# A rescaling of h moved behind a sparse attention, and its tail steps reordered

### What is the reference?

```python
x = first_block(...)                      # ends with: return rms_norm(h, g_final)
h = concatenate([meta, x])                # second_block, 272 tokens
for i in range(DEPTH):
    hn = rms_norm_2(h, attn_norm[i])
    h = h + dsa_attention(hn, ...)        # i = 0; fox_attention for i = 1
    h = h + sq_relu_mlp(rms_norm_2(h, mlp_norm[i]), ...)

# dsa_attention, per query: score, keep 64 keys, softmax over them
q, k, v, qi, ki, wi = split(hn @ w_in)
score = einsum('qh,qhs->qs', wi, relu(einsum('qhd,sd->qhs', qi, ki)))
_, idx = lax.top_k(where(causal, score, -inf), 64)
p = softmax(q . k[idx] * scale);  o = p . v[idx];  return o @ w_out
```

### Which lines change?

The eight `x2_dve` leave units 2 to 5: four go to steps 8 and 9 of the attention, and four into `resid_dve` of `out2`, each ahead of the sum that needs it (`scaled=4`). The transposition of the first tail group goes ahead of the loop, the tail's values go behind the transposition of a step, and ScalarE's and VectorE's tail steps move accordingly. The split of unit `out2` + 3 goes from step 8 to step 2. In `tail_values_pe` the 12 matmuls of a half are ordered by head, then by key tile.

```diff
--- before.py
+++ after.py
@@ -496,7 +496,7 @@
             if norm is not None:
                 norm_rstd(act, link, norm, cols)
 
-        def resid_dve(dve, name, kc, cols, norm, gname, ahead=0, banks=None):
+        def resid_dve(dve, name, kc, cols, norm, gname, ahead=0, banks=None, scaled=None):
             per = -(-kc // DC)
             for m in range(DC):
                 for u in range(per):
@@ -505,6 +505,10 @@
                     if m > 0 and u == 0 and gname is not None:
                         norm_dve(dve, norm, m - 1, cols, gname)
                 b = BSTART[name] + m
+                if scaled is not None:
+                    if m >= scaled:
+                        x2_dve(dve, m)
+                    dve.wait_ge(x2_done, m + 1)
                 dve.wait_ge(w_used, START[name] + (m + 1) * per)
                 src = bank[b % 4 if banks is None else banks[m]]
                 dve.tensor_tensor(h[:, m, cols], src[:, 0:width(cols)], h[:, m, cols],
@@ -1853,11 +1857,10 @@
             scores(0)
             first(19)
             scores(1)
+            tail_turn_pe(pe, 0)
             for s in range(1, 9):
                 if s >= 2:
                     pair_values_pe(pe, a, s - 2)
-                if s in (2, 6):
-                    tail_values_pe(pe, s // 4)
                 if s < 7:
                     scores(s + 1)
                 if s == 7:
@@ -1867,10 +1870,14 @@
                 if s == 1:
                     pe.wait_ge(y_rstd, RFIRST["dq"] + 8)
                 pair_turn_pe(pe, a, s - 1)
-                if s in (1, 5):
-                    tail_turn_pe(pe, s // 4)
+                if s == 1:
+                    tail_values_pe(pe, 0)
                 if s == 3:
                     tail_scores_pe(pe, 1)
+                if s == 5:
+                    tail_turn_pe(pe, 1)
+                if s == 6:
+                    tail_values_pe(pe, 1)
             part(0, (4, 5))
             part(1, (4, 5))
             part(2, (0, 1, 2, 3, 4, 5), first=True)
@@ -1977,18 +1984,22 @@
             for s in range(10):
                 if s < 8:
                     pair_biased_exp_act(act, a, s)
+                if s >= 2:
+                    out_hi(act, a, s - 2)
+                if s == 0:
+                    tail_copy_act(act, 0)
+                if 1 <= s <= 8:
+                    pair_turned_act(act, a, s - 1)
+                if s == 1:
+                    tail_out_act(act, 0)
+                if s == 2:
+                    split_hi(act, At(START["out2"] + AHEAD))
                 if s == 4:
                     tail_exp_act(act, 1)
-                if s >= 2:
-                    out_hi(act, a, s - 2)
-                if s in (2, 6):
-                    tail_out_act(act, s // 4)
-                if 1 <= s <= 8:
-                    pair_turned_act(act, a, s - 1)
-                if s in (1, 5):
-                    tail_copy_act(act, s // 4)
-                if s == 8:
-                    split_hi(act, At(START["out2"] + AHEAD))
+                if s == 5:
+                    tail_copy_act(act, 1)
+                if s == 6:
+                    tail_out_act(act, 1)
 
         def dsa_dve(dve, link):
             n0, b0 = START["ki"], BSTART["ki"]
@@ -2079,9 +2090,6 @@
                     normed(i - 1)
                 if i >= 2 and DSA[i - 2][0] != "dk":
                     second(i - 2)
-                if 2 <= i < 6:
-                    x2_dve(dve, 2 * (i - 2))
-                    x2_dve(dve, 2 * (i - 2) + 1)
                 if i == 18:
                     tail_queries(0)
                 if 6 <= i < 10:
@@ -2101,22 +2109,26 @@
                     for i in (2 * s, 2 * s + 1):
                         biased_max_dve(dve, a, i)
                 if s == 0:
+                    tail_norm_dve(dve, link, 0)
                     second(18)
                     second(19)
                 if s == 4:
                     tail_max_dve(dve, 1)
+                if s == 5:
+                    tail_norm_dve(dve, link, 1)
                 if 1 <= s <= 8:
                     pair_scale_dve(dve, link, a, s - 1)
-                if s in (1, 5):
-                    tail_norm_dve(dve, link, s // 4)
                 if s >= 2:
                     out_lo(dve, a, s - 2)
-                if s in (3, 7):
-                    tail_lo_dve(dve, s // 4)
                 if s == 2:
+                    tail_lo_dve(dve, 0)
                     tail_queries(1)
-                if s == 8:
                     split_lo(dve, At(START["out2"] + AHEAD))
+                if s == 7:
+                    tail_lo_dve(dve, 1)
+                if s >= 8:
+                    x2_dve(dve, 2 * s - 16)
+                    x2_dve(dve, 2 * s - 15)
 
         def dsa_rope(i):
             name, j = DSA[i]
@@ -2209,11 +2221,10 @@
         def tail_values_pe(pe, t):
             o = bank[1][:, 384:512]
             pe.wait_ge(t_pts, 2 * (t + 1))
-            for half_t in range(2):
-                for tile, rows, par in ((0, P, 0), (0, P, 1), (1, P, 0), (1, P, 1), (2, META, 0), (2, META, 1)):
-                    r = 2 * half_t + par
-                    g = 2 * t + half_t
-                    dst = o[64 * par:64 * par + 64, 32 * half_t:32 * half_t + 32]
+            for r in range(4):
+                g, par = 2 * t + r // 2, r % 2
+                dst = o[64 * par:64 * par + 64, 32 * (r // 2):32 * (r // 2) + 32]
+                for tile, rows in ((0, P), (1, P), (2, META)):
                     c = V0 + (g // 2) * 384 + tile * 128 + 64 * (g % 2)
                     mm = pe.matmul(dst, scr[0:rows, c:c + 64], tprobT[0:rows, 128 * tile + 32 * r:128 * tile + 32 * r + 32],
                                    start=tile == 0, stop=tile == 2, skip_group_check=True)
@@ -2437,8 +2448,7 @@
             resid_dve(dve, "dn1", FC1, FIRST, 4, "final")
             between_dve(dve)
             dsa_dve(dve, link)
-            dve.wait_ge(x2_done, DC)
-            resid_dve(dve, "out2", DC, WHOLE, 5, "mlp0", ahead=1, banks=OUT_BANKS["out2"])
+            resid_dve(dve, "out2", DC, WHOLE, 5, "mlp0", ahead=1, banks=OUT_BANKS["out2"], scaled=4)
             sqrelu_dve(dve, "up2", WHOLE, 5, 2 * FC1)
             resid_dve(dve, "dn2", FC2, WHOLE, 6, "kvn")
             forget_unit_dve(dve)
```

### What did one profiled run look like?

How to read it: one execution, slowest core, us unless ns; L and a number is a source line. 1 busy time by engine, 2 the same in 40 slices (tenths; PEclk the granted TensorE clock), 3 DMA queues, 4 the chain that set the end, 5 groups by cost and what they waited for, 6 DMA issues and landing times.

```text
span 1303.7 us, 28509 instructions
## 1 busy us (share of the span) xinstructions
PE 1267.7 (97%) x10353; PEld 1220.8 (94%) x10353; DVE 808.9 (62%) x1422; ACT 738.3 (57%) x1375; POOL 375.8 (29%) x416
## 2 busy tenths in 40 slices
PE   5999999999999999999999899999999999999999
PEld 5988999999988999999979589999999888999999
DVE  4686755556576655557689875555556665755544
ACT  5565766654455566665556764444436676544333
POOL 2011344421000144431234117771000320577200
PEclk9999999999999999999999899999999999999999
DMA  6632555566654455566445135556555443555665
GB/s 231 186 124 87 176 185 188 188 200 208 205 177 154 146 183 187 191 194 208 154 157 173 49 100 166 173 175 187 171 176 174 152 142 95 191 181 190 195 184 158
DMA packets 65990, 220.28 MB, mean 169 GB/s; under 512 B 9056, under 2 KB 13296, under 8 KB 65776
## 3 DMA queue, kind: packets, MB, share of 16 engines
q1 hardware_dynamic: 63568, 212.50, 51.4%
q10 hardware_dynamic: 2336, 6.58, 1.5%
HBM read 215.61 MB, written 1.08 MB: 166 GB/s over the span
## 4 chain that ended last, share of the span: by engine, by line
PE 84%; DVE 10%; ACT 3%; issue 1%; POOL 1%; DMA 1%; SPq 0%; ACTq 0%; DVEq 0%; POOLq 0%
PE bank L339 25%; PE bank L341 25%; PE bank L340 25%; DVE wlo L323 4%; DVE ulo L407 2%; PE bank L924 1%; PE bank L909 1%; ACT whi L318 1%; PE bank L906 1%; DVE h L510 1%; PE bank L1158 1%; ACT prob L962 1%; DVE scratch L2170 1%; DMA h<-xT 1%; PE bank L832 1%
## 5 line engine op out<-in xcount | busy, mean ns | idle before, releaser
L323 DVE TENSOR_TENSOR wlo<-raw,whi 128x1024 fp32r<-128x1024 f32 (+1 forms) x394 | 481.9, 1223 | 176.1 <-ACT whi L318 175.5
L339 PE MATMUL bank<-uhi,whi 128*128 128x256 f32 (+1 forms) x1848 | 533.3, 289 | 16.7 <-DVE wlo L323 14.0
L341 PE MATMUL bank<-uhi,wlo 128*128 128x256 f32 (+1 forms) x1848 | 525.0, 284 | 0.0
L340 PE MATMUL bank<-ulo,whi 128*128 128x256 f32 (+1 forms) x1848 | 524.4, 284 | 0.0
L318 ACT ACTIVATE whi<-raw 128x1024 fp32r<-128x1024 f32 (+1 forms) x394 | 410.6, 1045 | 182.7 <-PE bank L341 175.6
L339 PEld LDWEIGHTS bank<-uhi,whi 128*128 128x128 f32 x1848 | 349.9, 189 | 25.5 <-issue 20.6
L341 PEld LDWEIGHTS bank<-uhi,wlo 128*128 128x128 f32 x1848 | 350.2, 189 | 0.0
L340 PEld LDWEIGHTS bank<-ulo,whi 128*128 128x128 f32 x1848 | 348.8, 189 | 0.6
L339 PE MATMUL bank<-ahi,whi 128*128 128x256 f32 (+1 forms) x1176 | 334.9, 285 | 0.0
L341 PE MATMUL bank<-ahi,wlo 128*128 128x256 f32 (+1 forms) x1176 | 332.9, 283 | 0.0
L340 PE MATMUL bank<-alo,whi 128*128 128x256 f32 (+1 forms) x1176 | 332.6, 283 | 0.0
(11 more groups left out here) (288 smaller groups left out, 1247.5 us busy)
## 6 DMA issues: line engine op xcount, KB each, us to landing
raw<-stream SPq DMA_DIRECT2D x394, 512.0 KB, 4.1
scratch<-decay ACTq DMA_DIRECT2D x8, 416.0 KB, 3.6
scratch<-relh ACTq DMA_DIRECT2D x8, 384.0 KB, 3.4
scratch<-scratch SPq DMA_DIRECT2D x68, 34.0 KB, 2.5
constants<-consts SPq DMA_DIRECT2D x1, 1296.0 KB, 11.5
h<-xT SPq DMA_DIRECT2D x4, 256.0 KB, 5.9
out<-h SPq DMA_DIRECT2D x8, 128.0 KB, 3.8
h<-metaT SPq DMA_DIRECT2D x1, 64.0 KB, 11.1
```

The source lines that it names most:

```text
L323: dve.tensor_tensor(wlo[:, s, 0:w], raw[:, s, 0:w], whi[:, s, 0:w].bitcast(F32), ALU.subtract).then_inc(w_lo, 1)
L339: pe.matmul(dst, hi, a, start=first and i == 0, stop=False)
L340: pe.matmul(dst, hi, b, start=False, stop=False)
L341: mm = pe.matmul(dst, lo, a, start=False, stop=last and i == chunks - 1)
```

### What were the times without the change?

| | before |
|---|---|
| median of 3 runs | 1305.55 us (1302.54 to 1305.56) |
| profiled execution, own time | 1305.56 us |
| its span in the profile | 1303.7 us |
| TensorE matmul busy | 1267.7 us, 97% |
| VectorE busy | 808.9 us, 62% |
| ScalarE busy | 738.3 us, 57% |
| GpSimd busy | 375.8 us, 29% |
| chain that ended last | PE 84%, DVE 10%, ACT 3% |

### Did it help?

The edit cost 0.67% of the run time.

The changed kernel takes 1313.36 us (median of 4 runs, 1312.15 to 1315.43) against 1305.45 us of the kernel before (4 runs): ratio 1.0067, 95% interval 1.0048 to 1.0088. It is slower by about 8 us. In the profiled executions the spans are 1312.1 and 1303.7 us, 8.4 us apart, and what follows divides those 8.4 us.

What follows compares the result with a forecast made beforehand. TensorE was taken to bound almost the whole kernel, with the change acting on the exceptions. Minus 1.5, minus 1.7 and plus 2.3 summed to about minus 1 us: 1304.5 us, expected range 1300.5 to 1309.

Steps and rivals of the forecast that it cites:

- The moved split: Attention: the moved split of a weight unit falls where VectorE is busy 6.19 of 10 us, so it is free.
- The tail's matmuls: Attention: the first tail's 24 small matmuls, 1.90 us at the low clock, fill TensorE's wait for the copies of the probabilities.
- The new places as such: Attention: the first tail's matmuls and their second half, moved behind the transposes into TensorE's waits, gain 1.7 us.
- Four rescalings in the output projection: Output projection: TensorE waits without slack for VectorE's last correction; four rescalings of 0.564 us lose 2.3 us.
- The only way to a slower kernel that the prediction named: Output projection rescalings take 992 ns each, 4 us, and the attention gives nothing back: 1309.5 us; slower overall had chance 0.20.
- The lighter VectorE at the start of the input projection: Eight rescalings, 4.5 us, leave VectorE; its waits right behind absorb most, and 1.5 us of TensorE's idle time goes.
- The clock as the attention begins: TensorE's gap from 724 to 730 us rests on the unchanged top-k and first softmax, so the clock falls as before.

### Why was the prediction wrong?

The forecast was no measurable change, 1304.5 us in a range of 1300.5 to 1309; measured were 1313.36 us, 0.67% slower. The main cause is that the split of a weight unit was put into a step where VectorE must wait for ScalarE in the middle of the softmax chain: 4.24 us in the attention. The second is a new order of 24 small matmuls: 2.47 us there. The third, four rescalings in the output projection, was foreseen: 2.05 us. The attention is measured here from the first transposition of the head pairs' probabilities to the seventh pair's, each time in one profiled execution; by the medians of all executions the first two are closer, 3.5 and 4.0 us for the split and 3.3 and 3.8 for the order.

**The moved split was called free, since VectorE was busy only 6.19 of the 10 us there.** This step failed, and it is the largest. VectorE had the time, but it runs its instructions in order, and this one waits for ScalarE's half, which stands behind the copies of the transposed probabilities. VectorE idled 2.51 us in front of the split, did it at 739.95, and began the row maxima of the fourth pair at 741.09, 3.66 us behind the second pair's first transposition instead of 1.07; the scaling behind them came late too, and TensorE waited 2.40 us for it. With the split put back alone the kernel took 1309.87 us, 3.5 us less. With the old matmul order in both, the stretch from the first pair's transposition to the seventh's took 29.16 us with the early split and 24.92 without: 4.24 us. With only VectorE's half put back, TensorE's wait was gone, while ScalarE's half stayed early. The Trainium skill, in "Trainium Architecture — The Big Picture", section "Inside one NeuronCore", says that each engine has its own instruction stream and program counter and meets the others only through semaphores. The trace agrees, as the 2.51 us of idle time in front of the split show.

**The tail's matmuls were priced at 1.90 us and counted as a gain when moved.** This step failed too: the prediction looked at their place and put their new order at nothing. Before, neighbours wrote different halves of the 128 output partitions; in the changed order three in a row add into the same 64. Each one lasts as long as before (median 266 ns in the changed kernel, 267 with the old order put back at the same place), but the 24 took 3.73 us instead of 1.93 at the 1.2 GHz clock and 2.37 instead of 1.25 at 2.4 GHz, so what was lost is their overlap. With the order put back alone the kernel took 1310.07 us, 3.3 us less; in the attention, with the split put back in both, 27.39 us became 24.92, which is 2.47 us. What the totals show beyond that lies outside the attention, where the granted clock fell in some executions and not in others; whether the order has a part in it is not shown. The Trainium skill, in "TensorE: Matmul & The Clock Gate", section "Part 3: Packing small matmuls — row/col tiling", says that small matmuls whose outputs start at different partitions fall into different column groups of the array and run concurrently. The trace agrees: neighbours in different halves start within 0.01 us of each other, and neighbours in one half never less than 0.10 us apart at 1.2 GHz. That makes 1.25 of the 1.80 us, and 0.67 of the 1.12 at 2.4 GHz. The other 0.55 and 0.45 us come from changes between key tiles of 128 rows and the meta tile of 16: behind such a change the next matmul starts 0.22 us after the last one and not 0.11 (0.15 and not 0.06 at 2.4 GHz), and the new order has 7 of them in a group where the old one has 3. Adding into the same sum as the neighbour costs nothing of its own: an order that alternates between two sums in one half has the same 0.11 us between starts, and took 3.18 and 1.92 us with its 3 changes.

**The new places as such were to gain 1.7 us.** The sign was right and the size too large: with order, split and rescalings all undone and the new places kept, the stretch in the attention took 24.93 us, 1.06 less than before, but began 0.32 us later, and the whole kernel 1304.34 us, ratio 0.9995 (0.9984 to 1.0006), which is no measurable difference.

**Four rescalings in the output projection were to cost 2.3 us.** The mechanism was right, the size nearly. VectorE is the late engine there, each rescaling took 0.47 us and not 0.564, the last correction came 2.05 us later behind the attention, and TensorE waited 2.1 us instead of 0.3. The fall of the clock behind that wait was not forecast: from 793 to 796 us TensorE got 0.56 of its clock and did 13 matmuls, where the kernel with only the rescalings and the tail's places moved, and the same 2.1 us wait, did 23 in the 3 us behind it, at the full clock. Of five profiled kernels with this wait the clock fell behind it in three. The ten matmuls fewer are about the 1.12 us by which the rest of the changed kernel was longer. The only way to a slower kernel that the prediction named, rescalings of 0.992 us each, did not happen; the kernel became slower by the two terms that it had at nothing.

**The lighter VectorE at the start of the input projection was to give 1.5 us.** The profile before and after gives 0.28 us, with a granted clock of 0.83 from 672 to 682 us in the changed kernel where it had been 1.00; the pair of kernels that differ only in the rescalings, both at the full clock from 640 to 700 us, gives 1.05 us. As forecast, most was absorbed by waits that VectorE has right behind it. Moving the rescalings alone is thus near 1 us of net loss in the profiles, and the kernel with only them moved, beside the tail's new places, took 1306.04 us, ratio 1.0024 (1.0009 to 1.0038); four of its ten executions took 1308.65 us or more, at a lower mean clock, and none of those was profiled.

**The clock as the attention begins would stay low as before.** Right for 730 to 740 us, 0.60 before and 0.62 after. But the wait of 2.40 us was followed by a second stretch at the low clock, 0.83 from 740 to 750 where it had been 1.00, and that makes a part of the split's 4.24 us.

The terms of the trace add up: 0.28 us gained ahead of the attention, 5.51 lost in it (4.24 and 2.47, less 1.06, make 5.65), 2.05 in the output projection and 1.12 behind it, 8.40 in all, against a sum of about minus 1 that was forecast. What stays open: what ScalarE's early half costs by itself, and how often the clock falls behind each of the two waits, which moves a single total by more than 1 us.

### What carries over to other kernels?

A stretch with a low busy share takes more work only if that work waits for nothing: ask what an instruction waits for, and what stands behind it in the same engine's program, before calling an idle slot free. In a diff, read the loop order of small matmuls as closely as their place: neighbours that write different halves of the output partitions overlap (starts within 0.01 us), neighbours in the same half don't (0.11 us at 1.2 GHz), and each change between 128 and 16 rows doubles that distance. Where a total and its rivals lie within a few us, marks inside the trace separate the parts better than the totals, since the clock after a wait differs from one execution to the next.

### What did the hardware show that had not been expected?

Twelve fp32 matmuls of 64 output partitions and 32 columns, 24 records in the trace, took 1.25 us when neighbours alternated between partition halves, 1.92 us when they alternated between two sums in one half, and 2.37 us when three in a row added into one sum, at the full clock; at half the clock 1.93, 3.18 and 3.73 us, with a median duration of one record of 267 and 266 ns in the first and the last case. The step from the second to the third order is not the shared sum but the number of changes between 128 and 16 rows, 3 against 7 in a group: each made the next start come 0.22 us behind and not 0.11 at half the clock, 0.15 and not 0.06 at the full one. The same stretch of the same program took 31.50 us in one kernel and 33.80 us in another that differed only elsewhere, with a granted clock of 0.61 from 744 to 757 us in the second. Two kernels with the same 2.1 us wait at the end of the output projection had a clock of 0.56 and of 1.00 in the 3 us behind it.
